# RWKV preparation moved beside the input product, with its columns reordered and one stage of transposes left

**Trace summary.** How to read it: one execution, slowest core, us unless ns; L and a number is a source line. 1 busy time by engine, 2 the same in 40 slices (tenths; PEclk the granted TensorE clock), 3 DMA queues, 4 the chain that set the end, 5 groups by cost and what they waited for, 6 DMA issues and landing times. The chain is left out here.

```text
span 3752.7 us, 52644 instructions
## 1 busy us (share of the span) xinstructions
PE 3469.4 (92%) x21564; PEld 2818.8 (75%) x21564; DVE 1831.7 (49%) x2712; ACT 1292.4 (34%) x2088; POOL 236.8 (6%) x262
## 2 busy tenths in 40 slices
PE   7488999999999789999999889999999899999997
PEld 6286887788878578788877868778878667877886
DVE  5635554444453753444457464444453355444444
ACT  3322244322323643322233234332223374433221
POOL 1030010000000000000000200000000152000000
PEclk9799999999999899999999889999999799999998
DMA  4002131222223032222222013122232002312220
GB/s 161 1 4 72 46 124 68 90 90 98 92 82 113 1 113 78 79 101 90 89 82 84 3 69 123 57 92 99 92 113 85 23 2 77 114 66 92 90 101 34
DMA packets 42724, 289.77 MB, mean 77 GB/s; under 512 B 5475, under 2 KB 6243, under 8 KB 8860
## 3 DMA queue, kind: packets, MB, share of 16 engines
q1 hardware_dynamic: 42524, 286.92, 21.3%
HBM read 284.79 MB, written 2.12 MB: 76 GB/s over the span
## 5 line engine op out<-in xcount | busy, mean ns | idle before, releaser
L839 ACT ACTIVATE w_hi<-w_raw 128x2048 fp32r<-128x2048 f32 x112 | 214.7, 1917 | 861.6 <-PE ps L947 445.7
L307 DVE TENSOR_TENSOR w_lo<-w_raw,w_hi 128x2048 fp32r<-128x2048 f32 (+1 forms) x144 | 332.2, 2307 | 290.7 <-ACT w_hi L299 290.5
L945 PE MATMUL ps<-mlp_x_hi,w_hi 128*128 128x512 f32 x1024 | 411.3, 402 | 16.2 <-POOL mlp_x_lo L576 16.0
L946 PE MATMUL ps<-mlp_x_lo,w_hi 128*128 128x512 f32 x1024 | 409.0, 399 | 0.0
L947 PE MATMUL ps<-mlp_x_hi,w_lo 128*128 128x512 f32 x1024 | 408.9, 399 | 0.0
L967 PE MATMUL ps<-mlp_u_lo,w_hi 128*128 128x512 f32 x1024 | 404.5, 395 | 0.0
L968 PE MATMUL ps<-mlp_u_hi,w_lo 128*128 128x512 f32 x1024 | 404.5, 395 | 0.0
L966 PE MATMUL ps<-mlp_u_hi,w_hi 128*128 128x512 f32 x1024 | 404.3, 395 | 0.0
L299 ACT ACTIVATE w_hi<-w_raw 128x2048 fp32r<-128x2048 f32 (+1 forms) x145 | 274.9, 1896 | 237.8 <-PE ps L409 139.3
L409 PE MATMUL ps<-x_hi,w_hi 128*128 128x512 f32 x768 | 310.5, 404 | 26.8 <-PEq L269 16.3
L409 PE MATMUL ps<-x_lo,w_hi 128*128 128x512 f32 x768 | 307.6, 401 | 0.0
(11 more groups left out here) (608 smaller groups left out, 6261.7 us busy)
## 6 DMA issues: line engine op xcount, KB each, us to landing
w_raw<-in_weights SPq DMA_DIRECT2D x255, 1024.0 KB, 4.8
x_mem<-in_mem SPq DMA_DIRECT2D x4, 1024.0 KB, 4.8
hT<-in_x SPq DMA_DIRECT2D x1, 2048.0 KB
d_bias<-bias_rows SPq DMA_DIRECT2D x1, 2048.0 KB, 10.2
n_w<-in_cmp_w SPq DMA_DIRECT2D x1, 2048.0 KB, 7.5
out_h<-hT SPq DMA_DIRECT2D x1, 2048.0 KB, 6.3
t_xi<-in_ret_xi SPq DMA_DIRECT2D x1, 1024.0 KB, 7.3
w_raw<-in_weights SPq DMA_DIRECT2D x2, 512.0 KB, 3.2
```

The source lines that it names most:

```text
L307: dve.tensor_tensor(self.wlo[b % SPLIT][:, 0:width], self.raw[b % RAW][:, 0:width], self.whi[b % SPLIT][:, 0:width].bitcast(F32), ALU.subt ...
L839: act.activation(c.whi[b % SPLIT][:, :], c.raw[b % RAW][:, :], ACT.Copy).then_inc(c.hi_made.sem, 1)
L945: pe.matmul(c.ps[:, t, :], whi[:, k, cols], x_hi[:, k, :], start=k == 0, stop=False)
L946: pe.matmul(c.ps[:, t, :], whi[:, k, cols], x_lo[:, k, :], start=False, stop=False)
```

**Timings so far.**

| | us |
|---|---|
| median of 3 runs | 3753.04 (3749.45 to 3761.41) |
| the profiled execution | 3754.69, its span 3752.7 |
| PE busy | 3469.4 (92% of the span) |
| DVE busy | 1831.7 (49%) |
| ACT busy | 1292.4 (34%) |
| POOL busy | 236.8 (6%) |

**Reference program.**

```python
def rwkv7_time_mix(pa, mu, w0, w2, a0, a2, g2, k_k, k_a, r_k, ln_w, ln_b):   # pa: rmsnorm(x) @ w_in[:, :1792]
    pa = pa + (token_shift(pa) - pa) * mu
    r, k, v, wd, ad, gd = jnp.split(pa, ...)                 # 512, 512, 512, 64, 64, 128 columns
    w_log = -jax.nn.softplus(-(w0 + jnp.tanh(wd) @ w2)) - 0.5
    decay = jnp.exp(-jnp.exp(w_log))
    a = jax.nn.sigmoid(a0 + ad @ a2)
    g = jax.nn.sigmoid(gd) @ g2
    kk = hd(k * k_k)
    kk = kk / jnp.maximum(jnp.sqrt(jnp.sum(kk * kk, axis=-1, keepdims=True)), 1e-12)
    k = k * (1.0 + (a - 1.0) * k_a)
    y = wkv7_scan(r_h, hd(decay), k_h, v_h, -kk, kk * a_h)   # state * w + (state a) b + v k, read by r
    y = group_norm(y, ln_w, ln_b, A_GN_EPS)
    y = y + jnp.sum(r_h * k_h * r_k, axis=-1, keepdims=True) * v_h
    return y.reshape(bsz, s, A_WIDTH) * g
```

**Patch.** The weight columns are taken in the order low-rank inputs and gate, k, v, r. A new class `RwkvKeys` hangs the preparation of the keys onto `linear`: after each weight block it puts a step onto each engine's queue (TensorE: low-rank products after blocks 1 and 2, the key sums after 3, the spread after 4; VectorE: running sums, the inverse root, and the products of decays and keys). The token shift is one VectorE operation where it was two, with a second ScalarE copy of each tile in its place, scaled by 1 - mu. The sign and the factor of the log decay go into the scale of the exponentials. GpSimd's product in the preparation goes to VectorE. `rwkv_prepare` is gone; what remains is one stage, `rwkv_tokens`, with the four turns, the bonus sums and the decay of r. `rwkv_chunks` works as before, with three sets of its buffers laid over `r_cum`, `r_e` and `r_f`.

```diff
-    plan["rwkv"] = columns("hyb_w_in", 0, 0, 1792)
+    plan["rwkv"] = columns("hyb_w_in", 0, 1536, 1792) + columns("hyb_w_in", 0, 512, 1536) + columns("hyb_w_in", 0, 0, 512)
...
+DECAY = math.exp(-0.5)
+class RwkvKeys:
+    def __init__(self, c, sb, sh, a, kk, lw, cum, e, f, lora, rest, chunk_decay, mixed, tables):
+        self.c, self.sh, self.k, self.gd, self.a, self.kk, self.lw, self.cum, self.e, self.f = c, sh, sh[:, 4:8, :], sh[:, 13, :], a, kk, lw, cum, e, f
+        self.lora, self.rest, self.chunk_decay, self.mixed, self.tables = lora, rest, chunk_decay, mixed, tables
+        self.pick, self.spreads = sb("r_head_pick", [P, 4, 8]), sb("r_head_spread", [8, 4, P])
+        self.head_tables = Tables(c, "head_tables_landed", (self.pick[:, :, :], "head_pick"), (self.spreads[:, :, :], "head_spread"))
+        self.var, self.std, self.root0, self.half = (e[0:8, n, :] for n in range(4))
+        self.inv = self.std
+        self.tanh, self.lora_done, self.sigmoid, self.squared, self.summed, self.var_ready, self.root, self.step, self.inv_ready, self.spread, \
+            self.factor, self.exp_ready = \
+            (c.begin(n) for n in ("tanh_ready", "lora_done", "sigmoid_ready", "kk_ready", "kk_summed", "kk_var_ready", "kk_root_ready", "step",
+                                  "inv_ready", "spread", "gained", "exp_ready"))
+    def sp(self, sp, i):
+        if i == 0:
+            self.head_tables.issue(sp)
+    def pe(self, pe, i):
+        c = self.c
+        if i in (1, 2):
+            if i == 1:
+                self.tables.wait(pe)
+                pe.wait_ge(self.tanh.sem, self.tanh.at(1))
+            else:
+                pe.wait_ge(self.sigmoid.sem, self.sigmoid.at(5))
+            for n, j in enumerate((2 * i - 2, 2 * i - 1)):
+                cols = slice(P * j, P * j + P)
+                pe.matmul(c.ps[:, 4 + 2 * n, :], self.lora[0:64, cols], self.sh[0:64, 12, :], start=True, stop=True) \
+                  .then_inc(self.lora_done.sem, self.lora_done.up())
+                pe.matmul(c.ps[:, 5 + 2 * n, :], self.lora[64:128, cols], self.sh[64:128, 12, :], start=True, stop=True) \
+                  .then_inc(self.lora_done.sem, self.lora_done.up())
+        elif i == 3:
+            self.head_tables.wait(pe)
+            pe.wait_ge(self.sigmoid.sem, self.sigmoid.at(9))
+            for j in range(4):
+                pe.wait_ge(self.squared.sem, self.squared.at(j + 1))
+                mm = pe.matmul(c.ps[0:8, 4, :], self.pick[:, j, :], self.f[:, j, :], start=j == 0, stop=j == 3)
+            mm.then_inc(self.summed.sem, self.summed.up())
+        elif i == 4:
+            pe.wait_ge(self.inv_ready.sem, self.inv_ready.at(1))
+            for j in range(4):
+                pe.matmul(c.ps[:, 4 + j, :], self.spreads[:, j, :], self.inv, start=True, stop=True).then_inc(self.spread.sem, self.spread.up())
+    def act(self, act, i):
+        c, sigmoid, mixed = self.c, self.sigmoid, self.mixed
+        if i == 0:
+            act.wait_ge(mixed.sem, mixed.at(1))
+            act.activation(self.sh[0:64, 12, :], self.sh[0:64, 12, :], ACT.Tanh).then_inc(self.tanh.sem, self.tanh.up())
+            act.wait_ge(mixed.sem, mixed.at(2))
+            act.activation(self.gd, self.gd, ACT.Sigmoid).then_inc(sigmoid.sem, sigmoid.up())
+        elif i in (1, 2):
+            for n, j in enumerate((2 * i - 2, 2 * i - 1)):
+                act.wait_ge(self.lora_done.sem, self.lora_done.at(2 * j + 2))
+                act.activation(self.lw[:, j, :], c.ps[:, 4 + 2 * n, :], ACT.Sigmoid, bias=c.v("rwkv_w0", j)).then_inc(sigmoid.sem, sigmoid.up())
+                act.activation(self.a[:, j, :], c.ps[:, 5 + 2 * n, :], ACT.Sigmoid, bias=c.v("rwkv_a0", j)).then_inc(sigmoid.sem, sigmoid.up())
+            for j in (2 * i - 2, 2 * i - 1):
+                act.wait_ge(mixed.sem, mixed.at(j + 3))
+                act.activation(self.f[:, j, :], self.k[:, j, :], ACT.Square, scale=c.v("rwkv_k_k", j)).then_inc(self.squared.sem, self.squared.up())
+        elif i == 3:
+            act.wait_ge(self.var_ready.sem, self.var_ready.at(1))
+            act.activation(self.std, self.var, ACT.Sqrt).then_inc(self.root.sem, self.root.up())
+            for j in range(4):
+                act.activation(self.f[:, j, :], self.a[:, j, :], ACT.Identity, scale=c.v("rwkv_k_a", j), bias=self.rest[:, j:j + 1]) \
+                   .then_inc(self.factor.sem, self.factor.up())
+        elif i == 4:
+            act.wait_ge(self.step.sem, self.step.at(4))
+            for j in range(4):
+                act.activation(self.lw[:, j, :], self.cum[:, j, :], ACT.Exp, scale=DECAY).then_inc(self.exp_ready.sem, self.exp_ready.up())
+            act.activation(self.chunk_decay[:, :, :], self.cum[:, :, CH - 1:T:CH], ACT.Exp, scale=-DECAY).then_inc(self.exp_ready.sem, self.exp_ready.up())
+        elif i == 5:
+            act.wait_ge(self.spread.sem, self.spread.at(4))
+            for j in range(4):
+                act.activation(self.e[:, j, :], self.cum[:, j, :], ACT.Exp, scale=-DECAY).then_inc(self.exp_ready.sem, self.exp_ready.up())
+    def dve(self, dve, i):
+        c, step, exp_ready = self.c, self.step, self.exp_ready
+        by_chunk = lambda ap: ap.rearrange("p j (c t) -> p (j c) t", t=CH)
+        decays = bc(self.chunk_decay.rearrange("p j c -> p (j c)"), 2, CH)
+        if i in (2, 3):
+            for j in (2 * i - 4, 2 * i - 3):
+                dve.wait_ge(self.sigmoid.sem, self.sigmoid.at(2 * j + 2))
+                dve.tensor_tensor_scan(self.cum[:, j, :], c.keep[:, :], self.lw[:, j, :], 0.0, ALU.mult, ALU.add).then_inc(step.sem, step.up())
+        if i == 3:
+            dve.wait_ge(self.summed.sem, self.summed.at(1))
+            c.link(dve, dve.tensor_scalar(self.var, c.ps[0:8, 4, :], 1e-24, None, ALU.max), self.var_ready)
+            dve.wait_ge(self.root.sem, self.root.at(1))
+            c.link(dve, dve.reciprocal(self.root0, self.std), step)
+            c.link(dve, dve.scalar_tensor_tensor(self.half, self.root0, -0.5, self.root0, ALU.mult, ALU.mult), step)
+            c.link(dve, dve.tensor_tensor(self.half, self.half, self.var, ALU.mult), step)
+            dve.scalar_tensor_tensor(self.inv, self.half, 1.5, self.root0, ALU.add, ALU.mult).then_inc(self.inv_ready.sem, self.inv_ready.up())
+        elif i == 4:
+            for j in range(4):
+                dve.wait_ge(self.spread.sem, self.spread.at(j + 1))
+                ins = dve.scalar_tensor_tensor(self.kk[:, j, :], self.k[:, j, :], c.v("rwkv_k_k", j), c.ps[:, 4 + j, :], ALU.mult, ALU.mult)
+            c.link(dve, ins, step)
+            dve.wait_ge(self.factor.sem, self.factor.at(4))
+            dve.tensor_tensor(self.k, self.k, self.f[:, :, :], ALU.mult).then_inc(step.sem, step.up())
+        elif i == 5:
+            c.link(dve, dve.tensor_tensor(self.a, self.a, self.kk, ALU.mult), step)
+            dve.wait_ge(exp_ready.sem, exp_ready.at(5))
+            c.link(dve, dve.tensor_tensor(self.a, self.a, self.lw[:, :, :], ALU.mult), step)
+            c.link(dve, dve.tensor_tensor(self.lw[:, :, :], self.lw[:, :, :], self.k, ALU.mult), step)
+        elif i == 6:
+            dve.wait_ge(exp_ready.sem, exp_ready.at(9))
+            earlier = by_chunk(self.e)[:, :, 0:CH - 1]
+            dve.tensor_tensor(by_chunk(self.kk)[:, :, 1:CH], by_chunk(self.kk)[:, :, 1:CH], earlier, ALU.mult).then_inc(step.sem, step.up())
+            dve.scalar_tensor_tensor(by_chunk(self.cum), by_chunk(self.a), -1.0, decays, ALU.mult, ALU.mult).then_inc(step.sem, step.up())
+            dve.tensor_tensor(by_chunk(self.f), by_chunk(self.lw), decays, ALU.mult).then_inc(step.sem, step.up())
...
 def rwkv_mixer(c, y):
...
+        lw, cum, e, f = (sb(n, [P, 4, T]) for n in ("r_lw", "r_cum", "r_e", "r_f"))
+        chunk_decay = sb("r_chunk_decay", [P, 4, T // CH])
+        r, k, v, gd = sh[:, 0:4, :], sh[:, 4:8, :], sh[:, 8:12, :], sh[:, 13, :]
+        a, kk = y[:, 0:4, :], y[:, 4:8, :]
         with c.memory() as sb2:
             x_hi, x_lo = sb2("r_x_hi", [P, KD, T], F32R), sb2("r_x_lo", [P, KD, T], F32R)
-            PAD = 4
-            pad = sb2("r_pad", [P, PAD, T + 1])
+            PAD = 2
+            pad, stay, rest = sb2("r_pad", [P, PAD, T + 1]), sb2("r_stay", [P, 14]), sb2("r_rest", [P, 4])
+            order = [12, 13, *range(4, 12), *range(0, 4)]
             with c.stage("edge_set") as (block, edge_set):
                 @block.vector
                 def _(dve):
                     dve.memset(pad[:, :, 0:1], 0.0).then_inc(edge_set.sem, edge_set.up())
+                    for dst, name, n in ((stay, "rwkv_mu", 14), (rest, "rwkv_k_a", 4)):
+                        at = c.vec_at[name][0]
+                        dve.tensor_scalar(dst[:, :], c.vec[:, at:at + n], -1.0, 1.0, ALU.mult, ALU.add).then_inc(edge_set.sem, edge_set.up())
             mixed = c.begin("mixed")
             def evac(act, t, psum, done):
                 if t >= PAD:
```

(133 more changed lines are left out.)

**Estimate beforehand.** TensorE was taken to bound the input product, and nine serial stages, 84 us, to lie on the path behind it. These become 24 + 23 = 47 us, so 3753 - 38 gives 3715 us, range 3699 to 3729.

**Outcome.** New time over old: 0.9887, so faster.

The kernel takes 3711.7 us (median of 4 runs, 3704.92 to 3716.64), before 3753.78 (3749.45 to 3761.41). The ratio is 0.9887, with a 95% interval of 0.9872 to 0.9902, a gain of 42.1 us. The profiled execution has a span of 3709.3 us, against 3752.7.

A forecast was written before the change was run, and what follows sets the result against it.

The forecast's parts named there:

- The frame of the sum: From last token shift to last copy: 84 us, all on the path, become 24 + 23 = 47 us.
- The longer product stage: Input product with the key preparation moved in: grows by 13 + 2 + 9 = 24 us.
- 13 of matmuls: Input product: 16 added matmuls of 512 columns, about 3.3 us per four at the full clock, 13 us in all.
- 2 of waiting for the tanh: Input product: the first low-rank product waits on the tanh right after tile 3, 2 us.
- 9 of VectorE backlog: End of input product: VectorE passes make the stage end about 12 us behind the last matmul instead of 3.
- The stage of turns: Remaining stage behind the product: TensorE-bound, transposes 13.6, bonus sums 5.7, start and last copy some 3; 22 to 23 us.
- again at the low clock after the idle tail: Remaining stage behind the product: TensorE runs at the low clock, so 64 transposes are priced at 13.6 us.
- the chunks keep their length: Chunks behind the preparation: unchanged in length, so the gain of 37 to 38 us reaches the end.
- The slower side: Input product: in-order queues delay weight splits, six TensorE waits of 8 to 9 us, about 3765 us; chance 0.02.

**Why the prediction was right, and where its terms were off.**

**The main cause.** The largest part of the 42.1 us (3753.78 to 3711.7) comes from the overlap. Hiding the key preparation under a product in which VectorE and ScalarE had room gives 19.8 us: with the keys run behind the product instead, the kernel took 3731.51 us. Merging the turns and the bonus work into one stage is worth 8.8 us by the trace; the times alone, 3718.01 us with five stages and so 6.3 more, do not clear the spread of the runs. With both parts undone the kernel took 3742.35 us, and the chunks still started 16.8 us earlier than before (11 to 12 us by the times). What was left there are new formulas, a new column order and three stages fewer. VectorE worked 37.05 us between product and chunks instead of 48.18, and TensorE 31.43 instead of 38.30 for the same matmuls, at a clock of 0.71 instead of 0.65; how much each gave is open. In the traces the three parts add up to 44.9 of the 45.7 us by which the chunks start earlier; by the times they leave 4 to 5 us over, which is within the spread of the runs.

**The frame of the sum held.** The prediction took the 84 us between the last token shift and the chunks, all on the path, and replaced them by a longer product stage and one stage of turns. That is how it came out: 84.1 became 24.2 + 14.2 = 38.4 us, against 24 + 23 = 47 forecast. The forecast of 3715 us lies 3.3 us from the measured time, closer than its terms deserved.

**The longer product stage: the sum was right, its terms were not.** 24 us were forecast as 13 of matmuls, 2 of waiting for the tanh and 9 of VectorE backlog. The wait was 1.9 us, and the tail behind the last matmul 13.1 us where 12 were said. The matmuls were cheaper, 11.2 us: key sums 3.6 and spread 3.7 us, near the 3.3 priced for each, but the eight low-rank products took 3.9 us, not 6.6. They run in pairs on the two halves of the array's rows, which shows in TensorE's timeline after (start us, us):

```profile
50.79 0.67 PE L1691 MATMUL ps<-r_sh,r_lora 64*128 64x512 f32 x1 [1.90 <-ACT r_sh L1711]
50.80 0.69 PE L1693 MATMUL ps<-r_sh,r_lora 64*128 64x512 f32 x1
51.30 0.59 PE L1691 MATMUL ps<-r_sh,r_lora 64*128 64x512 f32 x1
51.33 0.59 PE L1693 MATMUL ps<-r_sh,r_lora 64*128 64x512 f32 x1
```

The group's 6.6 us in the profile before was read as the time of four matmuls, but the other group ran in the same 6.6 us. The Trainium skill, "TensorEngine Tiling (Array Packing)", section Key Properties, says that different tiles of the array can load weights and multiply in parallel; the trace agrees, with starts 10 to 30 ns apart. Of the 2.7 us that this saved, a drop of the clock took back 1.5: see the last section.

**The stage of turns: the step that failed.** The prediction held that this stage runs "again at the low clock after the idle tail", 22 to 23 us. It took 14.2. The clock was 0.50 only for the first 4 us, 0.63 for the next 2 and full for the last 8. TensorE's work took 13.14 us where 19.3 were priced (13.6 for the transposes, 5.7 for the bonus sums), which is mainly the clock, and start and last copy took 1.1 us where 3 were priced. The idle tail does cost something: with extra matmuls through it the stage took 11.8 us, at a clock of 1.00. So the mechanism was there, worth 2.4 us; what failed was carrying the stage's opening clock through all of it.

The merge is not what brought the clock back. With the same work in five stages in series it was 0.50 and 0.55 in the first two turns and 1.00 from the bonus stage on. In the kernel before, the last three turns came after 13.6, 3.6 and 7.7 us in which TensorE stood idle, and took 3.2 to 3.7 us each; in the five stages the waits behind the first turn were 0.9 to 3.3 us. Shorter waits fit as the reason, but not alone: the first turn before stood 1.0 us behind the matmuls ahead of it and still took 3.3 us. No run varied the waits by themselves.

**Behind the preparation: "the chunks keep their length" was nearly so.** The chunks started 45.7 us earlier, 8 more than the 37 to 38 forecast. By the spans of the two traced executions 43.4 us of it reached the end: 2.3 us were lost in later, unchanged stretches where TensorE was busy longer for the same instructions. The medians differ by 42.1, another 1.3 us less, which the spread of the runs covers. The small error of the total is thus partly luck: a stage priced 8 us too long, and a drift and spread behind it that nobody forecast and that took back about half of it.

**The slower side did not come.** Feared was a chain of in-order queues that splits the next weights late. TensorE's waits in the product, the start aside, were 1.9 us in all. VectorE was held at the inverse root until 91 us, but block 5 was needed only at 95.4. What remained with both parts undone, 11 to 12 us by the times, was no term of the sum of its own: it entered only by pricing the new passes and stages and leaving out the old.

**What to carry to other kernels.**

Price a move into a busy stage by what it adds to the engine that sets the pace and by what is left over at the stage's end, not by how much work is moved: here 45.4 us of serial work cost 25.7 us, 10.3 of them in the tail (13.1 us against 2.8). Read the clock for each few microseconds of a new stage, because it can come back within one: here it was full 6 us into the merged stage. Count overlapping groups of matmuls once, and look for VectorE operations that take much longer than usual beside GpSimd (here 6.80 us for four against 2.74).

**What the runs showed of the hardware.**

The clock fell once without any idle time. TensorE's timeline after: four matmuls over 8 rows of the array (8 records), and the product's matmuls behind them. Then a window inside the drop.

```profile
91.79 3.70 PE L1705 MATMUL ps<-r_e,r_head_spread 8*128 8x512 f32 x8
95.42 0.50 PE L409 MATMUL ps<-r_x_hi,w_hi 128*128 128x512 f32 x1
...
96.45 0.39 PE L409 MATMUL ps<-r_x_lo,w_hi 128*128 128x512 f32 x1
...
97.42 0.63 PE L409 MATMUL ps<-r_x_lo,w_hi 128*128 128x512 f32 x1
...
100.32 0.39 PE L409 MATMUL ps<-r_x_hi,w_lo 128*128 128x512 f32 x1
```

```profile
97.00:100.00 3.00, 3.00 (x9) 2.33 (x8) 2.09 (x4) 2.97 (x5) 0.00 (x0) 0.50 0.12 49
```

From 97 to 100 us the granted clock was 0.50 (1.2 GHz) with the engine busy throughout. The starts were 0.425 us apart instead of 0.23, which for eight matmuls is 1.5 us. The Trainium skill, "TensorE: Matmul & The Clock Gate", section What's actually happening, says that a gate sets the clock by how busy the array has been. Here it had been busy, but with 8 of its 128 rows. The drop came at the same place with the turns split, and already during the four narrow matmuls in the run with extra matmuls behind the product. In both runs with the keys taken out of the product the clock stayed at 1.00 over those microseconds. So the drop comes with the key steps in the product; whether these four matmuls are the reason is not shown, since no run varied them alone.

GpSimd slowed VectorE: four operations took 6.80 us (1.76 each) beside four of GpSimd's at 1.6 each, and 2.74 us without them. The Trainium skill, "SBUF — State Buffer", section SBUF: two separate sides, calls the port pair that the two share an exclusive lock which an instruction holds to its end; the run with GpSimd's part on VectorE agrees in that the slowdown went away with it. Whether VectorE slows GpSimd in turn no run shows.
